# Expert programs of ScalarE and VectorE written out, stage tensors shifted by 64 bytes, and one wait of TensorE placed behind the last unit

## The edit

ScalarE's and VectorE's loops over the four pairs become Python loops, so that the instructions of every pair stand in their programs with constant wait values. `root_of_eps` becomes a fifth column of `std`, and the filler tensor `gap` goes, by which all tensors of the stages lie at 64 modulo 128 bytes of a partition. TensorE's wait for the read-out of `next 4` to `next 7` moves from ahead of the pair's last unit to behind it.

```diff
--- before.py
+++ after.py
@@ -320,7 +320,6 @@
 
 
 SPREAD_BANK = 7
-GAP = 416
 FIRST_SPLITS = {2: 8, 3: 9, 5: 10}
 FILLS, FILLS_PER = plan_fills()
 
@@ -356,10 +355,9 @@
         mod = sb("mod", [P, DEPTH * 48, 2])
         gain = sb("gain", [P, DEPTH, 2, KT, 2])
         npass = sb("npass", [1, 1], i32)
-        std = sb("std", [P, TT])
-        root_of_eps = sb("root_of_eps", [P, 1])
+        std = sb("std", [P, TT + 1])
+        root_of_eps = std[:, TT:TT + 1]
         rstd = sb("rstd", [P, TT])
-        sb("gap", [P, GAP // 4])
         with ExitStack() as stack:
             sb = tensors(stack)
             sb("buffers_of_norm", [P, SQUARES, NT])
@@ -694,7 +692,7 @@
             for l in range(DEPTH):
                 copy(wg_hi[:, l, :, :], cols(f"wgates_{l}").rearrange("p (k c) -> p k c", c=16)).then_inc(small_hi, 1)
             copy(ro_hi[:, :, :], cols("router").rearrange("p (k c) -> p k c", c=NE)).then_inc(small_hi, 1)
-            nc.scalar.activation(root_of_eps[:, :], cols("eps"), ACT.Sqrt)
+            nc.scalar.activation(root_of_eps, cols("eps"), ACT.Sqrt)
 
             def squares(kt, width):
                 if kt >= SQUARES:
@@ -941,7 +939,7 @@
                                 copy(y_hi[:, 512 * half:512 * half + 512], ps[:, :], scale=gcol[:, :]
                                      ).then_inc(y_hi_ready, 1)
 
-                with t.loop(NE // 2, {**unit_loops("pair", fill_loops("pair")), y_hi_ready: 4}, NE // 2):
+                for _ in t.turns(NE // 2, {**unit_loops("pair", fill_loops("pair")), y_hi_ready: 4}):
                     expert(0)
                     expert(1)
             t.loops.append((passes - 1, fill_loops("pass")))
@@ -1507,7 +1505,7 @@
                                 STT(y_lo[:, c_], ps[:, :], gcol[:, :], y_hi[:, c_].bitcast(f32),
                                     ALU.mult, ALU.subtract).then_inc(read_of(f"y {x} {half}"), 1)
 
-                with t.loop(NE // 2, {**unit_loops("pair", fill_loops("pair")), **per_pair}, NE // 2) as i_pair:
+                for i_pair in t.turns(NE // 2, {**unit_loops("pair", fill_loops("pair")), **per_pair}):
                     for x in range(2):
                         expert(x, i_pair * 2 + x)
                 give_back("final back", range(4))
@@ -2036,9 +2034,6 @@
                                 pe.wait_ge(*t.free(f"y {x} 1"))
                             if part == 0:
                                 pe.wait_ge(*t.read(f"T {x} {c}"))
-                            if j == UPE - 1 and x:
-                                for i in (4, 5, 6, 7):
-                                    pe.wait_ge(*t.read(f"next {i}"))
                             for kk in range(2):
                                 sl = arrived(n, kk)
                                 ft = 2 * part + kk
@@ -2061,6 +2056,8 @@
                             last.then_inc(full_of(f"T {x} {c_t}"), 1)
                         for i in NEXT_FILLS.get(j, []) if x else []:
                             gather(f"next {i}", i, ds(e + 1, 2))
+                    for i in (4, 5, 6, 7) if x else []:
+                        pe.wait_ge(*t.read(f"next {i}"))
 
                 for i_pair in t.turns(NE // 2, unit_loops("pair", fill_loops("pair"))):
                     for x in range(2):
```

## The computation

```python
D_MODEL = 1024; D_FF = 2816; N_EXPERTS = 8; TOP_K = 2; SEQ = 256; DEPTH = 2

def swiglu(u, w1, w3, w2):
    return (jax.nn.silu(u @ w1) * (u @ w3)) @ w2

def moe_swiglu(xf, router, w1, w3, w2):
    logits = xf.astype(jnp.float32) @ router.astype(jnp.float32)
    top_v, top_i = lax.top_k(logits, TOP_K)
    gates = jax.nn.softmax(top_v, axis=-1).astype(xf.dtype)
    ...
    yb = lax.map(expert_block, (xb, blk_e)).reshape(cap, dm)   # swiglu of each expert's tokens
    return jnp.zeros_like(xf).at[tok_buf].add(yb * gate_buf[:, None])
```

## Baseline

| | before |
|---|---|
| median of 3 runs | 1761.03 us |
| the profiled execution | 1754.03 us, span 1752.2 us |
| TensorE (PE) busy | 1682.7 us (96%) |
| VectorE (DVE) busy | 1310.4 us (75%) |
| ScalarE (ACT) busy | 931.6 us (53%) |
| DMA engines' share, mean rate | 65.1%, 233 GB/s |
| chain that ended last | PE 89%, DVE 5%, issue 3%, ACT 2% |

### Its profile

One profiled execution on the slowest core, in us unless ns is written; L12 is line 12 of the kernel. 1 busy time (PEld: TensorE's weight loads), 2 busy tenths in 40 slices (PEclk: granted clock), 3 DMA queues, 4 the chain that ended last, 5 costly groups with the idle time before them and its releaser, 6 DMA issues.

```text
span 1752.2 us, 25019 instructions
## 1 busy us (share of the span) xinstructions
PE 1682.7 (96%) x8292; PEld 1374.9 (78%) x8292; DVE 1310.4 (75%) x1817; ACT 931.6 (53%) x1223; POOL 41.3 (2%) x35
## 2 busy tenths in 40 slices
PE   7999998999999999999879999999998999999997
PEld 2776887788888888887778888878887888878886
DVE  3665666686766645656667899798987999889987
ACT  3434246332122123432547777677776777777775
POOL 0000010200000000100120000000000000000000
PEclk9999999899999999999989999999999999999999
DMA  8564201275555544252118999899997999989993
GB/s 316 181 216 145 96 25 49 82 229 177 175 179 192 190 146 144 83 182 73 48 55 284 394 327 381 302 345 369 347 367 257 379 360 361 348 279 373 342 385 134
DMA packets 111580, 408.17 MB, mean 233 GB/s; under 512 B 12384, under 2 KB 12384, under 8 KB 111328
## 3 DMA queue, kind: packets, MB, share of 16 engines
q1 hardware_dynamic: 111456, 406.59, 65.1%
HBM read 405.49 MB, written 1.05 MB: 232 GB/s over the span
## 4 chain that ended last, share of the span: by engine, by line
PE 89%; DVE 5%; issue 3%; ACT 2%; DMA 1%; POOL 0%; DVEq 0%; ACTq 0%; SPq 0%; POOLq 0%
PE bank L1524 26%; PE bank L1526 26%; PE bank L1525 26%; DVE wlo L968 1%; PE bank L1617 1%; PE bank L1971 1%; PE bank L2059 1%; PE bank L1582 1%; PE bank L1604 1%; DMA raw<-stream 1%; PE bank L1989 1%; PE bank L1702 1%; PE bank L1553 1%; PE bank L1836 1%; DVE h L1446 0%
## 5 line engine op out<-in xcount | busy, mean ns | idle before, releaser
L677 ACT ACTIVATE whi<-raw 128x1024 fp32r<-128x1024 f32 x456 | 460.1, 1053 | 363.1 <-PE bank L1526 351.5
L968 DVE TENSOR_TENSOR wlo<-raw,whi 128x1024 fp32r<-128x1024 f32 x456 | 538.0, 1220 | 79.7 <-ACT whi L677 78.1
L1524 PE MATMUL bank<-whi,xe_hi 128*128 128x512 f32 (+1 forms) x768 | 293.1, 382 | 10.6 <-DVE wlo L968 10.6
L968 DVE TENSOR_TENSOR wlo<-raw_more,whi 128x1024 fp32r<-128x1024 f32 x240 | 282.3, 1220 | 17.2 <-ACT whi L677 13.1
L1525 PE MATMUL bank<-wlo,xe_hi 128*128 128x512 f32 (+1 forms) x768 | 288.5, 376 | 0.0
L1526 PE MATMUL bank<-whi,xe_lo 128*128 128x512 f32 (+1 forms) x768 | 288.5, 376 | 0.0
L1524 PE MATMUL bank<-u_hi,whi 128*128 128x512 f32 (+1 forms) x672 | 250.1, 372 | 13.5 <-DVE wlo L968 5.3
L677 ACT ACTIVATE whi<-raw_more 128x1024 fp32r<-128x1024 f32 x240 | 243.1, 1055 | 34.1 <-PE bank L1526 31.3
L1526 PE MATMUL bank<-u_hi,wlo 128*128 128x512 f32 (+1 forms) x672 | 247.6, 368 | 0.0
L1525 PE MATMUL bank<-u_lo,whi 128*128 128x512 f32 (+1 forms) x672 | 247.3, 368 | 0.0
L1524 PEld LDWEIGHTS bank<-whi,xe_hi 128*128 128x128 f32 x768 | 144.8, 188 | 40.7 <-DVE wlo L968 14.2
(11 more groups left out here) (246 smaller groups left out, 1990.7 us busy)
## 6 DMA issues: line engine op xcount, KB each, us to landing
raw<-stream SPq DMA_DIRECT2D x528, 512.0 KB, 5.9
raw_more<-stream SPq DMA_DIRECT2D x240, 512.0 KB, 6.0
h<-tokens SPq DMA_DIRECT2D x1, 2048.0 KB, 14.1
out<-result SPq DMA_DIRECT2D x4, 256.0 KB, 2.6
par<-params SPq DMA_DIRECT2D x1, 721.5 KB, 4.2
```

The lines of the kernel that those rows point to most:

```text
L677: nc.scalar.activation(whi[slot_of_split(n)][:, c], src, ACT.Copy).then_inc(hi_ready, 1)
L968: TTn(wlo[slot_of_split(n)][:, c], raw_half(n, i)[0], whi[slot_of_split(n)][:, c].bitcast(f32), ALU.subtract).then_inc(lo_ready, 1)
L1524: mm(dst, a_hi, b_hi, start=start, stop=False)
```

## Timing with the edit

The changed kernel takes 1733.53 us (median of 4 runs, 1732.43 to 1733.94) against 1760.88 us before (1754.14 to 1762.11). The profiled execution has a span of 1730.3 us, against 1752.2 us.

A forecast was written before the change was run, and what follows sets the result against it. TensorE was taken to bound the expert stage, idling only at pair changes. At most 14 us to be had, less 1 us for VectorE's copies, nothing for the shift: 1761 - 13 = 1748 us, range 1739 to 1759 us.

The forecast's parts named there:

- Where TensorE loses time: Expert stage: TensorE is busy without a gap inside a pair and loses time only where a pair ends.
- How much it loses there: Three changes of expert pairs: TensorE idles 4.22, 5.02 and 3.96 us, 13.2 us in all.
- at most 14 us: Upper bound on the whole gain: 13.2 us at the pair changes and about 0.8 us at the fourth pair.
- What the loss consists of: Pair changes: 3.12 us of ScalarE's hardware loop turn, and TensorE's wait for the 0.70 us copy into `xe_lo`; both removed.
- The moved wait: TensorE's wait is met when the pair's last unit is done; about 0.8 us more gained at the fourth pair.
- 1 us left for VectorE's copies: Pair changes: VectorE's copies of `xe_lo` still come there, so 1 us of the gain is left for them.
- The shift "changes no amount of work, and I give it nothing": Stage tensors shifted by 64 bytes: no change in the amount of work, so no gain or loss counted.
- The strongest way to be slower: ScalarE and VectorE fetch three more pairs of instructions, stalling about 25 us within pairs: 1773 us; slower by over 0.5%: 0.06.

## Looking back

### Why the forecast was wrong, and what was right in it

The main cause of the 27 us is twofold, and the forecast knew only the first half. About 16 us come from the three changes of expert pairs, where ScalarE's and VectorE's hardware loops kept TensorE without split weights: with those loops alone written out the changes fell by 13.0 us and the kernel took 1745.15 us instead of 1760.43. About 8 us come from the new addresses of the stage tensors, which shorten the time between two of TensorE's products in the experts by about 1%: with the shift alone, a stretch of 72 products and 4 transposes took 16.94 us instead of 17.17, and the kernel 1750.42 us. With the shift taken back from the changed kernel, it took 1740.54 us instead of 1733.53.

- **Where TensorE loses time.** The forecast said that it idles only where a pair ends and not inside one. Right: with programs written out and the wait moved, a change took 26.34 us, which is, within 0.02 us, the way from one expert to the next inside a pair and the gathers, 24.45 + 1.91 us.
- **How much it loses there.** The forecast took the 13.2 us of span less busy time. The same work timed between two fixed points, the transposes on either side of a change, shows 16.4 us: 31.63, 32.45 and 31.37 us before, 26.34 where nothing is lost. A product's record is 0.39 us long while products start 0.23 us apart, so 0.16 us of every pause lies hidden under the record ahead of it, and the second product behind a pause starts 0.1 us late. The first change had four pauses, of 0.86, 0.90, 1.14 and 1.32 us, together the 4.22 us that were read; the time lost was 5.3 us, about 0.26 us more for each pause. A mis-sized term, by 3 us. With the shift added to this, the bound of "at most 14 us" was far too low.
- **What the loss consists of.** The forecast named ScalarE's turn of the loop and TensorE's wait for `xe_lo`. Both are there, but VectorE's turn is a third part, hidden behind ScalarE's: with ScalarE alone written out the changes fell by only 5.5 us, and VectorE then stood still for 3.28 us. Most of what a turn costs is the standstill of the engine ahead of its first instruction (3.43 us on ScalarE at the first change). The two loads of ScalarE's tables that came with each turn cost 0.5 to 0.6 us of a change when they were put back without the loop; what they add behind a standstill was not separated.
- **The moved wait.** The forecast said that it is met by the time the last unit is done, and gives back 0.8 us more at the fourth pair. Right: the pause of 0.86 us ahead of that unit is gone, and from the last transposes to the end of the fourth pair's last product it took 7.89 us instead of 8.98. The stretch to the kernel's end got 0.9 us shorter, but what follows that product varied from 14.9 to 16.6 us between kernels. At the three changes the move brought 2.2 us in all while the loops stood, and nothing at the first (a pause of 0.86 us went, the next grew from 0.90 to 2.01), and 3.4 us once they were gone.
- **1 us left for VectorE's copies.** Not needed: no pause of TensorE is left at a change, with VectorE busy for 24.35 of 26.34 us where only the shift was taken back.
- **The shift "changes no amount of work, and I give it nothing".** This is the step that failed, a term put at nothing for the reason that the work is the same. The work is the same, but each product takes longer or shorter by where its operands lie: 8.0 us over the stage, more than the error of all other terms. The page before could not show it, since TensorE was busy for 30.51 of 30.51 us: an engine that is busy all the time can still be paced by something. Five placements of the tensors gave 17.17, 16.94, 16.90, 16.80 and 16.80 us for the same 72 products and 4 transposes. In the dense layer ahead of the experts, the products with the one operand that moved took 232.7, 233.3 or 227.2 ns depending on that operand's place, and those between them whose operands kept their distance 226.7 to 227.1 ns. The Trainium skill's page SBUF — State Buffer (section SBUF: two separate sides) says that TensorE, ScalarE and VectorE's own pair of ports never wait on anyone. The constant 227 ns beside the same work of the other engines is in line with that. Why a product's own operands cost by their place stays open.
- **The strongest way to be slower**, more instructions to fetch over nearly full DMA engines and stalls within pairs, did not happen. The changed kernel fetches less, not more, as these lines of the two pages show (the queue's instruction packets: count, MB and share), first before, then after:

```profile
q14 instruction: 55, 0.45, 0.1%
```

```profile
q14 instruction: 42, 0.34, 0.1%
```

In the trace of before, six of those packets start within about 13 us of one another at each turn (1132.8, 1133.4, 1135.0, 1135.9, 1143.0 and 1145.6 us at the first), the first two while ScalarE stands still from 1131.2 to 1134.6 us; after, a single one starts there, at 1134.8 us. That the engines waited for these packets fits the times but was not isolated: writing the pairs out also took away the registers from which the loops computed their waits, and no run kept the one without the other. The Trainium skill's page Runtime: NRT & Kernel Launch (section Instruction fetch mechanics) says that a taken branch to a target outside the sequencer's two pages forces a fetch ahead of execution. The trace is in line with that, with packets in ScalarE's standstill of 3.43 us.

The sum of the terms as measured is 16.1 us at the changes (16.4 regained, and 0.1 us longer each with the shift), 8.0 us by the addresses and 0.9 us at the end, 25.0 us. Where the other 2 us between the medians lie is not shown; the part ahead of the expert stage, which took 950.5 us in one trace and 953.6 in the other, with TensorE's granted clock at 0.98 and 0.97, varies by more than that.

### What to carry to other kernels

Size a loss by fixed points, the same work timed at a place that is undisturbed and at the place in question, and not by span less busy time, which hid 3 of 16 us here. A hardware loop on a helper engine can cost the whole pipeline when the buffers between it and the bottleneck hold less than its turn, as they did here: two units of 2.9 us ahead, less VectorE's own work on them, against a standstill of 3.0 to 4.3 us on each of two engines. When a change moves tensors in memory, even as a by-product, treat the pace of TensorE's products as open until it is measured: with programs written out and the wait moved, one line that moves the stage tensors by 128 bytes was worth more (1740.5 to 1721.4 us) than either edit of the loops and waits.

### What was unexpected about the hardware

- The time between two products of 512 columns, at a granted clock of 1.00 (the level of 2.4 GHz), depends on the operands' addresses: 233.7 ns at worst and 227.6 ns at best in the experts, with the same instructions. The worst had the operands 128 bytes apart modulo 256, the best at the same place. The Trainium skill's page TensorE: Matmul & The Clock Gate (section Back-to-back issue gap) gives N / 2.4 + 2.5 ns as the gap of an isolated product, which makes 215.8 ns for 512 columns, an estimate by that page. No placement here came below a mean of 226.7 ns, with one weight load for each product.
- The dense layer ahead of the experts gained only from the move by 128 bytes: from the 1750th to the 3250th of TensorE's products the kernel took 325.1 us before, with the shift of the change and with the shift taken back, and 322.4 us with the stage tensors moved by 128 bytes. There the weights are the stationary operand, and 64 bytes between the operands cost as much as 128 (233.3 and 232.7 ns, against 227.2 at the same place); in the experts, where the weights are the moving one, they cost less (231.5 and 233.7 ns, against 228.9).
- A load of ScalarE's tables took 1.28 us in every case, and the next instruction started 0.02 us behind it. Two of them, added at each change of expert pairs where ScalarE had time to spare, lengthened the change by 0.5 to 0.6 us.
